# First units on unscaled input, first taps on another engine, and the second MoE's order: four edits in a two-block network

## The chip, the cores and the metric

The kernel runs on one core of a Trainium2 chip. A core has five engines with their own instruction streams: TensorE (PE, matrix products and transposes into PSUM, eight banks of 128 x 512 floats), VectorE (DVE), ScalarE (ACT), GpSimd (POOL) and SyncE (SP, here only transfers). They wait for each other on semaphores. Transfers from memory are issued by SP and ScalarE, one queue each, and run on 16 DMA engines. The metric is the device time of the whole kernel in microseconds (us); lower is better.

## The reference, cut to what matters

256 tokens of width 1024 pass through two blocks. The first has an even layer (a gated short convolution and window means, cross-attention, a dense SwiGLU) and an odd layer (a conformer convolution, cross-attention, a MoE of 8 experts, 2 for each token). The second has two layers, each with an attention mixer and a MoE of 4 groups of 4 experts. All is in float32.

```python
def rmsnorm(x, g):                       # before every part
    return x * rsqrt(mean(x * x, -1) + EPS) * g

def even_mixer(xn, w_in, conv_a, pool_w, pool_scale, w_out):
    h, gb, gc, u = split(xn @ w_in, 4)   # xn = rmsnorm(x, ev_norm_mix); w_in is 1024 x 2048
    y = concat([gb * depthwise_conv(gc * h, conv_a),      # 3 taps
                pool_mixer(u, pool_w, pool_scale)])       # four window means
    return y @ w_out

def conformer_conv(xn, ...):
    a, g = split(xn @ pw1_w + pw1_b, 2)
    h = depthwise_conv(a * sigmoid(g), dw_w) + dw_b       # 31 taps, 1024 channels
    return silu(layernorm(h, ln_g, ln_b)) @ pw2_w + pw2_b

def hier_moe(t, wg, bg, we, be, w_gate, w_up, w_down):
    gsel = top1(t @ wg + bg)             # one of 4 groups for each token
    # within it the 2 best of 4 experts, weighted by softmax
    # expert: silu(t @ w_gate) * (t @ w_up) @ w_down, 256 hidden
```

## The kernel before, in words

The kernel is one launch, with an instruction stream written out by hand for each engine. Activations lie with the channels on the 128 partitions, in eight chunks of 256 tokens: `h` (the running sum), `xn` (the normalised input), `memT` (the memory), `z`, `kT`, `vtok`, `att` and `sq` are reused from stage to stage. Weights stream into a ring of seven slots of 2 MB (`SLOTS`). SP issues the blocks in the order in which they are used; before each it waits until the slot's former block has been read (`free_slot`). A PSUM bank is a `Fill`: PE waits until the bank's former content was read (`open_bank`), and signals `bank_full` when it is written.

A linear layer is cut into blocks of 512 output columns and units of 256 columns: `unit` (L1483) makes 2 x 8 products of a 128 x 128 weight tile with 256 tokens, and its `middle` is work put between the two halves. `norm` describes a normalisation: ScalarE squares pairs of chunks (`squares`), VectorE adds them (`add_squares`), PE sums over the partitions (`pe_mean_squares`), ScalarE takes the root, VectorE inverts it (`inv_root`), PE spreads it over the partitions (`spread_root`) and VectorE scales `h` into `xn` (`normalise`). `busy` runs dummy products of zeros on PE. Later norms use `raw_norm`: the first two units behind the norm read `h` times the gain (`raw_pair`, `raw_unit`), and VectorE scales their results in PSUM by the root (`even`); units from the third on read `xn`. The first norm of the kernel does not.

The order at the start, which the change rewrites: SP issues the first half of x, fourteen small row transfers (gains and biases), and the first blocks; ScalarE the identity, the second half of x, the other rows, mem, constants, counts and pool weights, and then squares. PE (L2330 on) transposes x in four fills of four transposes, runs the whole first norm, transposes the rows into columns (`cols`), then the memory (four fills), and then the eight units of `ev_in` (`ev_w_in`, blocks in the order 3, 0, 2, 1). VectorE copies each fill into `h` or `memT` (L3995). `ev_out` follows (L2381).

The convolution: VectorE makes the gated product `cpad` of two chunks at a time (L4091) while PE is in the first projection, and then 31 taps for each of the eight chunks (`convolve`, L4068; the first tap is L4074, the others L4077). Chunks 0 to 3 are done in halves beside the projection, 4 to 7 behind it. PE meanwhile makes the keys and values of the second cross-attention, and then the mean over channels (`means`, L1581), with 22 dummies ahead of its last two products.

The second MoE, once for each layer (`pe_experts` L2165, `act_experts` L2969, `dve_route2` L3779, and SP from L1425): VectorE takes each token's group, PE counts the tokens of every group by products with a triangle of ones (`count_tokens`), and VectorE sorts the four groups by load. The order goes into `order2`; SP reads the four places of it into registers (`value_load`) and issues the groups' weights by them. VectorE writes the matrices by which PE gathers the tokens (L3832, `gather_ready`), and PE gathers (L2180) and starts on the first group (L1915).

The second attention of the second block (PE from L2564): `scores`, `turned` and `values` of eight pairs of heads are interleaved, and from the third pair on products of the output projection (`out_part`, L1547) are put between them.

ScalarE loads a table of functions when a function needs another table; the load stands in its stream right ahead of that function.

## Time and profile before

| what | value |
|---|---|
| median of three runs | 2224.07 us (2223.38 to 2224.77) |
| profiled execution | 2222.8 us, span 2220.7 us |
| PE busy | 2162.8 us, 97% of the span |
| VectorE busy | 726.2 us, 33% |
| ScalarE busy | 375.7 us, 17% |
| bytes read | 637 MB, 287 GB/s over the span |
| chain that ended last | PE 88%, DVE 7%, DMA 2%, ACT 1%, SP's queue 1%, issue 1% |

PE's busy share says little: products are pipelined, and dummies count as work. The chain is read backwards from the last instruction, at each step to what released it. PE has nearly all of it, in the first MoE (L1870, L2019) and in the linear layers (L1487). The shares are means over stages with different limits: the transfers move 400 GB/s and more in the middle third of the span and little in the attention stages.

### The profile page before, as it was taken

To read this page: it belongs to the slowest core of one execution; us is meant where nothing else is said; L and a number is where in the kernel's file an instruction comes from.
4 is the path that set the end of the run, shared out by engine and by line. 5 is a ranking of instruction groups with operands and counts; after the bars stand their busy time and mean duration, and the time that the engine had idled before them with its cause. 6 is when DMAs were issued, how large, how long until landed. Compare 5 with 4: busy or idle time off the path is not lost.

```text
span 2220.7 us, 31976 instructions
## 1 busy us (share of the span) xinstructions
PE 2162.8 (97%) x13490; PEld 1258.0 (57%) x13490; DVE 726.2 (33%) x1627; ACT 375.7 (17%) x790; POOL 1.2 (0%) x9
## 2 busy tenths in 40 slices
PE   7999999999999999999999999999999999989998
PEld 6877888888588434333333333333577533867533
DVE  4486221229958301010101011101244312465312
ACT  2102100001122211011111011110213311244312
POOL 0000000000000000000000000000000000000000
PEclk9999999999999999999999999999999999999999
DMA  9698246384439799999999999999820499700696
GB/s 337 217 368 327 76 179 238 114 282 155 152 139 372 290 389 374 409 412 408 413 404 410 408 411 409 410 409 409 325 97 1 193 409 387 266 1 1 269 409 255
DMA packets 213708, 640.38 MB, mean 288 GB/s; under 512 B 14619, under 2 KB 30513, under 8 KB 199217
## 3 DMA queue, kind: packets, MB, share of 16 engines
q1 hardware_dynamic: 210908, 633.97, 74.0%
q10 hardware_dynamic: 2645, 4.23, 0.6%
q8 instruction: 112, 1.84, 0.3%
q14 instruction: 43, 0.35, 0.0%
HBM read 637.11 MB, written 1.05 MB: 287 GB/s over the span
## 4 chain that ended last, share of the span: by engine, by line
PE 88%; DVE 7%; DMA 2%; ACT 1%; SPq 1%; issue 1%; ACTq 0%; DVEq 0%
PE bank L1870 21%; PE bank L1487 15%; PE bank L2019 10%; PE bank L1793 7%; PE bank L1915 4%; PE bank L1807 3%; PE bank L1566 3%; DVE att L4077 3%; PE bank L1969 3%; PE bank L1907 3%; PE bank L1555 2%; PE bank L2088 1%; PE bank L1502 1%; PE bank L1982 1%; DVE att L3679 1%; PE bank L2005 1%
## 5 line engine op out<-in xcount | busy, mean ns | idle before, releaser
L1870 PE MATMUL bank<-ring,xn 128*32 128x512 f32 (+1 forms) x3424 | 441.6, 593 | 0.1
L1487 PE MATMUL bank<-xn,ring 128*128 128x256 f32 x1408 | 310.0, 381 | 0.8 <-ACT xn L3100 0.8
L1870 PEld LDWEIGHTS bank<-ring,xn 128*32 128x32 f32 (+1 forms) x3424 | 133.1, 114 | 283.0 <-issue 281.2
L1487 PEld LDWEIGHTS bank<-xn,ring 128*128 128x128 f32 x1408 | 267.8, 191 | 38.7 <-issue 2.5
L2019 PE MATMUL bank<-ring,att 128*32 128x512 f32 x1824 | 201.0, 593 | 1.3 <-ACT att L2878 1.3
L3594 DVE TENSOR_TENSOR sq<-att,bank 32x512 f32<-32x512 f32 (+1 forms) x65 | 44.6, 686 | 392.9 <-ACT att L2889 391.5
L1793 PE MATMUL bank<-xn,ring 128*128 128x256 f32 x640 | 138.9, 379 | 0.0
L2019 PEld LDWEIGHTS bank<-ring,att 128*32 128x32 f32 x1824 | 58.9, 110 | 135.1 <-issue 135.1
L1793 PEld LDWEIGHTS bank<-xn,ring 128*128 128x128 f32 x640 | 121.6, 190 | 16.5
L2889 ACT ACTIVATE att<-bank 64x512 f32<-64x512 f32 (+1 forms) x115 | 67.8, 590 | 348.5 <-PE bank L1870 283.5
L2878 ACT COPY att<-bank 128x384 f32<-128x384 f32 (+1 forms) x72 | 31.4, 436 | 487.5 <-PE bank L2005 334.1
L3679 DVE SCALAR_TENSOR_TENSOR att<-ring,cs,att 128x512 f32<-128x512 f32 x133 | 100.0, 752 | 4.7
L4077 DVE SCALAR_TENSOR_TENSOR att<-z,cols,att 128x256 f32<-128x256 f32 x240 | 95.5, 480 | 0.1
L1915 PE MATMUL bank<-ring,xn 128*32 128x512 f32 x768 | 84.8, 593 | 1.5 <-DMA ring<-moe_w_up 1.1
L1807 PE MATMUL bank<-att,ring 128*128 128x256 f32 x320 | 69.9, 379 | 0.0
L1907 PE MATMUL bank<-ring,att 128*64 128x512 f32 x304 | 67.4, 593 | 2.2 <-DMA ring<-od_moe_down 1.6
L3586 DVE TENSOR_TENSOR sq<-att,bank 64x512 f32<-64x512 f32 x21 | 14.5, 692 | 163.5 <-ACT att L2889 163.5
L1807 PEld LDWEIGHTS bank<-att,ring 128*128 128x128 f32 x320 | 60.4, 190 | 8.0
L1870 PE MATMUL bank<-z,xn 128*32 128x512 f32 (+1 forms) x448 | 61.4, 593 | 0.6 <-ACT xn L2929 0.6
L3572 DVE TENSOR_TENSOR att<-att,bank 128x256 f32<-128x256 f32 x22 | 9.3, 421 | 152.9 <-ACT att L2869 152.9
L1555 PE MATMUL bank<-xn,ring 128*128 128x256 f32 x256 | 57.8, 381 | 0.2 <-ACT xn L2828 0.2
L1915 PEld LDWEIGHTS bank<-ring,xn 128*32 128x32 f32 x768 | 26.4, 110 | 53.0 <-issue 52.1
(442 smaller groups left out, 2199.1 us busy)
## 6 DMA issues: line engine op xcount, KB each, us to landing
ring<-od_moe_gu SPq DMA_DIRECT2D x196, 1024.0 KB, 15.0
ring<-od_moe_down SPq DMA_DIRECT2D x49, 2048.0 KB, 16.4
ring<-ada_w SPq DMA_DIRECT2D x24, 2048.0 KB, 8.0
ring<-moe_w_gate SPq DMA_DIRECT2D x32, 1024.0 KB, 18.2
ring<-moe_w_up SPq DMA_DIRECT2D x32, 1024.0 KB, 18.0
ring<-moe_w_down SPq DMA_DIRECT2D x16, 2048.0 KB, 21.0
z<-od_moe_gu SPq DMA_DIRECT2D x28, 1024.0 KB, 13.8
ring<-ev_w_in SPq DMA_DIRECT2D x10, 2048.0 KB, 19.6
```

The source lines that it names most:

```text
L1487: mm = nc.tensor.matmul(ps[:, c * T:(c + 1) * T], kblk(b)[:, k, u * T + c * P:u * T + (c + 1) * P], x[:, k, :], start=k == 0, stop=k == KD ...
L1555: mm = nc.tensor.matmul(PSB[f.b][:, c * T:(c + 1) * T], kblk(b)[:, k, u * T + c * P:u * T + (c + 1) * P], mixed[:, k, :], start=k == 0 and ...
L1566: mm = nc.tensor.matmul(ps[:, 0:n], x[:, k, c * P:(c + 1) * P], kblk(b)[:, k, c0:c0 + n], start=k == 0, stop=k == KD - 1)
L1793: mm = nc.tensor.matmul(ps[:, half * T:(half + 1) * T], kblk(b)[:, k, j * P:(j + 1) * P], src[:, k, :], start=k == 0, stop=k == KD - 1)
L1807: mm = nc.tensor.matmul(PSB[st.y[m // 2].b][:, m % 2 * T:(m % 2 + 1) * T], rblk(x.down)[:, j, m * P:(m + 1) * P], hid[:, s % 2, j, :], sta ...
L1870: mm = nc.tensor.matmul(PSB[r.fill.b][j * w:(j + 1) * w, :], xn[:, k, st.at + at:st.at + at + w], rows_[:, half, c * WBLK:(c + 1) * WBLK], ...
L1907: low, high = [nc.tensor.matmul(PSB[f.b][half * HP:(half + 1) * HP, :], hid[:, s % 2, j, 0:HP], rblk(x.down)[:, j, half * 512:(half + 1) * ...
L1915: return nc.tensor.matmul(PSB[f.b][j * QP:(j + 1) * QP, :], src[:, k, at:at + QP], eblk(b)[:, k], start=k == 0, stop=k == KD - 1)
L2019: return nc.tensor.matmul(PSB[f.b][t * QP:(t + 1) * QP, :], hid[:, x.c % 2, j, at:at + QP], rblk(x.down)[:, j, half * 512:(half + 1) * 512 ...
L2889: nc.scalar.activation(to, PSB[r.fill.b][rows_, :], ACT.Silu).then_inc(sg_ready, 1)
L3679: ins = nc.vector.scalar_tensor_tensor(y, w[:, k, :], cs[:, k:k + 1], y, ALU.mult, ALU.add)
L4077: ins = nc.vector.scalar_tensor_tensor(y, x, w, y, ALU.mult, ALU.add)
```

## The change

There are five groups of edits. (1) At the start SP issues both halves of x, then the row of the first gain, then the first half block and the second half block of the first projection with semaphores of their own, and only then the rows. PE runs ten dummies, transposes the gain's row and the tokens, runs ten more dummies and starts the projection: units 0 and 1 read `memT`, into which VectorE writes `h` times the gain, and the norm's sums and its root lie between. The rows are transposed between the halves of unit 1, the memory behind it. The memory's mean squares move from behind unit 1 to behind unit 3, its root from unit 3 to unit 5. The memory's tokens lie in `kT` and the counts in `vtok`, as `memT` and `z` are in use. ScalarE squares before it issues mem, the constants, the counts and the pool weights. (2) In the convolution the first taps of chunks 2 to 7 are activations on ScalarE. (3) Five dummy activations load a table ahead of the place that needs it, and a sixth stands at the kernel's start. (4) In the second MoE each register is loaded only ahead of its group's first block; the sort takes the largest keys with one maximum instruction, reads the counts from PSUM, and writes the order before the slots. (5) In the second attention the first chunk of the output projection stands ahead of the fifth pair's scores.

```diff
@@ the plan: banks and the first norm
-        turn_fills = [fill_turn((h_ready, count(h_ready, 1) + 1)) for _ in range(4)]
-        norm_ev = norm(4)
-        col_fills = [fill_turn((cols_ready, i + 1)) for i in range(2)]
-        turn_fills += [fill_turn((h_ready, count(h_ready, 1) + 1)) for _ in range(4)]
+        turn_fills = [fill(bank, (h_ready, count(h_ready, 1) + 1)) for bank in (4, 6, 2, 3)]
+        mix_col_fill = fill(1, (cols_ready, 1))
+        norm_ev = raw_norm(4, memT, 5)
+        col_fills = [fill(bank, (cols_ready, i + 2)) for i, bank in enumerate((6, 4))]
+        turn_fills += [fill(bank, (h_ready, count(h_ready, 1) + 1)) for bank in (6, 4, 6, 4)]
+        turn_at[0] = 3
...
@@ SP
-            sp.dma_start(x_tok[:, 0, :], A["x"][0][0:P, :]).then_inc(tokens_landed, 16)
+            for c in range(TC):
+                sp.dma_start(x_tok[:, c, :], A["x"][0][c * P:(c + 1) * P, :]).then_inc(tokens_landed, 16)
+            sp.dma_start(*MIX_ROW).then_inc(mix_row_landed, 16)
+            first_at = A_W * EV_BLOCKS[0]
+            for u, landing in enumerate((first_unit_landed, slot_landed[blocks[0].slot])):
+                dst, src = col_load(A["ev_w_in"][0], first_at + u * T, T, u * T)(blocks[0])
+                sp.dma_start(dst, src).then_inc(landing, 16)
             for dst, src in SMALL[:ROWS_BY_SP]:
                 sp.dma_start(dst, src).then_inc(rows_landed, 16)
-            for i in range(SLOTS):
+            for i in range(1, SLOTS):
                 load(i)
...
                     if i == st.blocks_begin:
                         sp.wait_ge(order_ready, st.route.order + 1)
-                        group = [sp.value_load(order2[0:1, st.l * EG + g:st.l * EG + g + 1], min_val=0, max_val=EG - 1)
-                                 for g in range(EG)]
+                    if i >= st.blocks_begin and blocks[i].group == len(group):
+                        place = st.l * EG + len(group)
+                        group.append(sp.value_load(order2[0:1, place:place + 1], min_val=0, max_val=EG - 1))
                     free_slot(i)
@@ PE, the start
+            pe.wait_ge(ones_set, 3)
+            for _ in range(10):
+                nc.tensor.matmul(PSB[IDLE_BANK], no_bits, zero_row, start=True, stop=True)
             pe.wait_ge(ident_landed, 16)
-            pe.wait_ge(ones_set, 3)
+            pe.wait_ge(mix_row_landed, 16)
+            nc.tensor.transpose(open_bank(mix_col_fill)[:, 0:KD], rows[0:KD, 0, :], ident[0:KD, 0:KD])\
+                .then_inc(bank_full[mix_col_fill.b], 1)
             pe.wait_ge(tokens_landed, 32)
...
             for i in range(4):
                 turn_tokens(i, turn_fills[i])
-            pe_norm(norm_ev)
-            pe.wait_ge(rows_landed, 16 * N_ROWS)
...
-            pe.wait_ge(mem_landed, 16)
-            for i in range(4, 8):
-                turn_tokens(i, turn_fills[i])
+            def turn_rows():
+                pe.wait_ge(rows_landed, 16 * N_ROWS)
...
+            for _ in range(10):
+                nc.tensor.matmul(PSB[IDLE_BANK], no_bits, zero_row, start=True, stop=True)
             for i, (b, u, f) in enumerate(ev_in.units):
-                if u == 0:
+                if i == 0:
+                    pe.wait_ge(first_unit_landed, 16)
+                elif i == 1 or u == 0:
                     landed(b)
-                unit(b, u, f, xn, normed(norm_ev) if i == 0 else None)
                 if i == 1:
+                    unit(b, u, f, norm_ev.raw, None, turn_rows)
+                    pe.wait_ge(mem_landed, 16)
+                    for j in range(4, 8):
+                        turn_tokens(j, turn_fills[j])
+                else:
+                    raw_unit(norm_ev, i, b, u, f)
+                if i == 3:
                     pe_mean_squares(norm_mem, 0)
-                if i == 3:
+                if i == 5:
                     spread_root(norm_mem)
@@ PE, the second attention
             for i, u in enumerate(pairs_[2:], 2):
+                if i == 2:
+                    out_part(od2.out, 0, 1, mixed_at)
                 if i + 2 < len(pairs_):
                     scores(pairs_[i + 2])
-                out_part(od2.out, 0, i - 1, mixed_at)
+                if i > 2:
+                    out_part(od2.out, 0, i - 1, mixed_at)
@@ ScalarE
+            def load_table(of):
+                nc.scalar.activation(unread, ones[:, 0:1], of)
...
             def act_experts(st, begin):
+                load_table(ACT.Sqrt)
                 squares(st.norm, h)
...
-            act.dma_start(x_tok[:, 1, :], A["x"][0][P:T, :]).then_inc(tokens_landed, 16)
+            act.wait_ge(ones_set, 1)
+            nc.scalar.activation(roots[:, 2, 0:TC], ones[:, 0:TC], ACT.Sqrt)
             for dst, src in SMALL[ROWS_BY_SP:]:
                 act.dma_start(dst, src).then_inc(rows_landed, 16)
+            squares(norm_ev, h)
             act.dma_start(m_tok, A["mem"][0].rearrange("(c p) d -> p c d", p=P)).then_inc(mem_landed, 16)
             act.dma_start(const[:, P:], consts_dram[:, P:]).then_inc(const_landed, 16)
             for dst, src in EARLY:
                 act.dma_start(dst, src).then_inc(small_landed, 16)
-            squares(norm_ev, h)
             root(norm_ev)
+            copy_unit(ev_in, lambda i: z[:, 4 * EV_BLOCKS[0]:4 * EV_BLOCKS[0] + 2, :], 0, of=norm_ev)
...
             root(norm_od)
+            load_table(ACT.Sigmoid)
...
+                if i:
+                    act.wait_ge(glu_ready, 2 * i + 2)
+                    for k in (2 * i, 2 * i + 1):
+                        nc.scalar.activation(conv_y[:, k, :], cpad[:, k, 0:T], ACT.Identity, scale=col("od_dw_w", k),
+                                             bias=col("od_dw_b", k)).then_inc(first_taps, 1)
             act_memory_kv(kv1)
+            load_table(ACT.Sqrt)
...
+            load_table(ACT.Sqrt)
             squares(norm_moe, h)
@@ VectorE, the second MoE's route
+                step(nc.vector.memset(g_no_key, -1.0))
...
-                nc.vector.tensor_copy(kT[:, 7, 0:(TC + 1) * EG], full(f)[:, 0:(TC + 1) * EG]).then_inc(bank_free[f.b], 1)
-                freed(f)
-                chain(nc.vector.scalar_tensor_tensor(g_slot_of, g_slot_of, 1.0, chosen, ALU.add, ALU.mult))
+                sorted_slots = full(f)[:, 0:TC * EG].rearrange("p (c g) -> p c g", c=TC)
+                sorted_tokens = PSB[f.b][:, TC * EG:(TC + 1) * EG]
...
-                chain(nc.vector.tensor_tensor(g_key, g_tokens, group_tie, ALU.add))
-                chain(nc.vector.tensor_tensor(g_above, ... ALU.is_gt))
-                chain(nc.vector.tensor_reduce(g_rank, g_above, AX.X, ALU.add))
-                chain(nc.vector.tensor_tensor(g_ith, g_rank ..., numbers ..., ALU.is_equal))
+                chain(nc.vector.tensor_tensor(g_key, sorted_tokens, group_tie, ALU.add))
+                chain(nc.vector.max(g_sorted, g_keys))
+                chain(nc.vector.tensor_tensor(g_ith, g_key ..., g_sorted[:, 0:EG] ..., ALU.is_equal))
                 chain(nc.vector.tensor_tensor(g_above, g_ith, numbers.unsqueeze(1).to_broadcast(square), ALU.mult))
                 chain(nc.vector.tensor_reduce(g_order, g_above, AX.X, ALU.add))
                 nc.vector.tensor_copy(order2[0:1, layer * EG:(layer + 1) * EG], g_order[0:1]).then_inc(order_ready, 1)
+                chain(nc.vector.scalar_tensor_tensor(g_slot_of, sorted_slots, 1.0, chosen, ALU.add, ALU.mult))
...
+                nc.vector.tensor_copy(g_tokens, sorted_tokens).then_inc(bank_free[f.b], 1)
+                freed(f)
@@ VectorE, the start and the convolution
+            nc.vector.tensor_copy(col("ev_norm_mix", 0, KD), full(mix_col_fill)[:, 0:KD]).then_inc(cols_ready, 1)
+            dve.wait_ge(cols_ready, 1)
             for i in range(4):
                 turned_tokens(i, turn_fills[i])
-
-            normalise(norm_ev, vec("ev_norm_mix"), given=(cols_ready, 2))
+                raw_pair(norm_ev, vec("ev_norm_mix"), i)
+            normalise_raw(norm_ev, ev_in.units[0][2])
+            even(ev_in.units[1][2])
...
+                        if j == 0 and k >= 2:
+                            continue
                         if j == 0:
                             ins = nc.vector.tensor_scalar(y, x, w, col("od_dw_b", k), ALU.mult, ALU.add)
                         else:
-                            after(tap[k])
+                            if j == 1 and k >= 2:
+                                dve.wait_ge(first_taps, k - 1)
+                            else:
+                                after(tap[k])
```

## Rows read from the trace of the kernel before

**Rows 1.** timeline of the start: start us, us, engine, line, operation, count [idle before]

```profile
6.23 3.65 PE L2334 MATMUL bank<-const,z 128*128 128x128 f32 x16 [6.23 <-DMA z<-x]
...
7.36 0.69 DVE L3995 COPY h<-bank 128x512 f32<-128x512 f32 x1 [7.36 <-PE bank L2334]
7.80 0.85 ACTq L3046 DMA_DIRECT2D z<-mem  x1
...
9.67 2.38 PE L1597 MATMUL bank<-zeros 128*128 128x512 bf16 x10
...
12.94 2.14 DVE L3332 TENSOR_TENSOR sq<-sq 128x512 f32<-128x512 f32 x3 [2.33 <-ACT sq L2700]
...
24.24 2.82 PE L2334 MATMUL bank<-const,z 128*128 128x128 f32 x12 [3.67 <-DVE xn L3407]
```

**Rows 2.** chain that ended last, in order of time: start us, us, what

```profile
27.06 15.46 PE bank L1487 x64
42.52 0.79 PE bank L1613 x8
43.30 13.92 PE bank L1487 x64
...
86.80 13.81 PE bank L2381 x64
...
554.54 0.65 DVE att L4074 x2
...
2004.77 0.87 PE bank L1734 x8
```

**Rows 3.** stretches: us, busy PE, PEld, DVE, ACT, POOL; clock, DMA share, GB/s

```profile
730.00:740.00 10.00, 9.44 (x90) 4.10 (x93) 4.57 (x28) 0.64 (x2) 0.00 (x0) 1.00 0.17 44
900.00:1000.00 100.00, 99.45 (x762) 34.43 (x761) 11.94 (x23) 10.20 (x20) 0.00 (x0) 1.00 1.02 411
```

**Rows 4.** stretches, PE alone: busy, granted clock, DMA share, GB/s

```profile
6.23:7.09 0.86, 0.86 (x4) 1.00 0.72 116
24.00:25.00 1.00, 0.76 (x4) 0.50 1.06 379
```

**Rows 5.** timeline of the convolution's end

```profile
597.77 4.91 PE L1597 MATMUL bank<-zeros 128*128 128x512 bf16 x22
...
603.00 1.13 PE L1589 MATMUL bank<-att,mean_of 128*128 128x256 f32 x4 [0.32 <-DVE att L4077]
```

**Rows 6.** timeline of another norm that works on unscaled input

```profile
478.89 0.62 DVE L3341 TENSOR_SCALAR kT<-h,cols 128x256 f32<-128x256 f32 x2
```

**Rows 7.** transfers from 1907 to 1911, all packets

```profile
DMA packets 1361, 1.40 MB, mean 350 GB/s; under 512 B 0, under 2 KB 1360, under 8 KB 1360
```

**Rows 8.** transfers from 0 to 60: issue, count, size, us to landing

```profile
z<-mem ACTq DMA_DIRECT2D x1, 1024.0 KB, 10.0
```

**Rows 9.** timeline of the first layer's route in the second MoE

```profile
1745.03 0.17 DVE L3810 COPY kT<-bank 128x12 f32<-128x12 f32 x1 [0.72 <-PE bank L2153]
...
1746.67 0.16 DVE L3823 CAST order<-kT 1x4 int32<-1x4 f32 x1
...
1749.24 0.96 SPq L1382 DMA_DIRECT2D ring<-moe_w_gate  x2
...
1762.17 10.08 PE L1915 MATMUL bank<-ring,xn 128*32 128x512 f32 x92 [1.06 <-DMA ring<-moe_w_up]
```

**Rows 10.** timeline of the second layer's route

```profile
2062.73 1.28 ACT L2715 ACT_TABLE_LOAD   x1
...
2063.34 0.16 DVE L3308 TENSOR_SCALAR roots<-bank 128x2 f32<-128x2 f32 x1 [1.62 <-PE bank L1613]
...
2064.03 0.20 ACT L2715 ACTIVATE roots<-roots 128x2 f32<-128x2 f32 x1
...
2085.96 14.37 PE L1915 MATMUL bank<-ring,xn 128*32 128x512 f32 x132 [0.16 <-issue]
```

**Rows 11.** timeline of PE behind the fifth pair's scores

```profile
1997.82 0.30 PE L1734 MATMUL bank<-const,memT 128*128 128x128 f32 x1 [0.94 <-DVE att L4252]
```

48 lines of the change are left out of this document (27 added, 21 removed).

## The prediction, made before the changed kernel ran

> **What bounds the kernel now.** I read the page's chain of waits first: PE holds most of it, so time can be won only where PE stands still or does work that is not the result. Then I read the same chain in order of time and looked for places where another engine holds it. Four of them are touched. At the start PE transposes the tokens from 6.23 [rows 1], the chain goes on through squares, sums, a root, columns and the scaling of xn on VectorE, twelve transposes of the memory follow, and the first projection unit starts only at 27.06 [rows 2]. In the convolution VectorE's taps hold the chain to the end. In each second MoE stage a sort on VectorE, the weights' transfer and the gather stand between router and experts. Last I asked for the long first MoE with the table of stretches: from 900 to 1000 the transfers run at 411 GB/s and PE is busy for 99.45 of 100 us, but from 730 to 740 the DMA engines are 17% busy [rows 3]. So that stream starts when PE frees slots, and whatever comes off before 730 moves it as a whole.
>
> **The start, the term that decides.** The projection is linear in x, so units 0 and 1 now take x times the gain and are scaled afterwards; PE need not wait for the root. Both halves of x lie on SP's queue, then a 4 KB row, then two half blocks. PE began at 6.23 on the landing of x [rows 1]; the bytes ahead of it are the same, the row is small, and I keep 6.2.
>
> The 16 transposes took 3.65, 0.228 each [rows 1]. The twelve of the memory took 0.235 each, at a granted clock of 0.50 [rows 1, 4]; eight later ones took 0.109 each [rows 2]. The column says 1.00 at 6.23 [rows 4], but by their pace the first ones went at the lower level, 1.2 GHz. PE had done nothing before them. The ten dummies behind them took 0.24 each [rows 1], as the 22 of the convolution, 0.22 [rows 5], so the clock had risen by then. Now PE runs ten dummies from about 1.2; at the lower level, 0.45 each, they last until about 5.7, close to the landing of x. I take the upper level from there: 16 transposes in 1.75, done at 8.0, ten more dummies to 10.2.
>
> VectorE is then slower than PE: a copy of 0.69 [rows 1], two products of 0.31 [rows 6], and 0.05 between, 1.36 per pair of chunks. The first copy starts at 6.9, the last product ends at 12.4, the three sums of 2.14 [rows 1] end at 14.6; ScalarE's squares run beside the copies. Unit 0 reads a half block, 1.05 MB in 1 KB rows. A stretch of such packets ran at 350 GB/s [rows 7], so 3.0 behind x: landed at 9.2, the early bound. The late one: mem, 1 MB beside other traffic, took 10.0 from issue [rows 8], and the half block is issued at about 2: 12. I take 10, near the row of its own packet size, and unit 0 starts at 10.2. Its first eight products (half of 6.96, as two units take 13.92 [rows 2]) wait for the last pair and end by 13.9. The mean squares wait for the sums, 14.6 to 15.4 (0.79 [rows 2]); the other half ends at 18.9, the spread root at 19.1, unit 1 with five row transposes in it at 26.6. The memory's transposes are paced by VectorE, one scaling of 0.7 and three copies, to 29.4. Unit 2 started at 43.30 and ev_out at 86.80, 43.5 later [rows 2]. The memory's mean squares now stand inside that, 0.8 more. So ev_out starts at 73.7: **13.1 earlier**.
>
> The Trainium skill, "DMA: Bandwidth & Descriptors", Bandwidth (Measured), gives 6.15 us for one transfer of 1 MB, twice what the row gives. By that price the first half block lands at about 12.4, unit 0's first half ends at 15.9, past the sums at 14.6, and the sum is 1.3 smaller.
>
> What moves with it: ScalarE issues mem, the constants, the counts and pool_w after the squares, from 12.5, with 0.85 for mem's, the longest [rows 1]. Four end by 15.9, the variance comes at 15.6, and the root is wanted at 18.9, so it is covered. Mem lands at 22.5 by the 10.0 of rows 8 and is wanted at 26.6. The column copies and the Silu stand behind unit 0's copy, where ScalarE waits anyway. Unit 1 wants all rows at 22.6; they lie behind both half blocks (6.0) and land at about 15. VectorE starts its pool work later against the units, but PE wants that after unit 6. SP issues four more transfers at the front; what they push back, block 1, is wanted at 29.4.
>
> **Convolution.** Six first taps go to ScalarE. Two of them lie beside the first projection, which PE sets. The other four are two pairs of 0.65 [rows 2]: VectorE ends 1.3 earlier. But ahead of the last two means PE runs 22 dummies, from 597.77 for 4.91, to 602.68, and waited only 0.32 for the taps [rows 5]; nothing in the change shortens these. PE is late next. Bounds 0 and 1.3, and I take **0.3**.
>
> **Tables loaded ahead.** Six loads move into idle time of ScalarE. A load costs only where it ends after the value it serves. In the second layer's route the variance is ready at 2063.50, the load holds the root to 2064.03 [rows 10]: 0.5. Elsewhere no load stands on the chain; PE's sums or VectorE end later. Bounds 0 and 1.28 for each, and I take **0.5** in all. The Trainium skill, "ScalarE: Activation LUTs", What ACT_TABLE_LOAD costs, adds a drain of 1.38 us to a load; here the root starts 0.02 after the load ends [rows 10]. By the page's price this term would be 1.9.
>
> **Sort and registers.** From the sort's result at 1745.03 to the order's copy at 1746.67 are nine operations, 0.2 apart [rows 9]. Afterwards there are six: no evacuation, one maximum instead of compare and reduce, the slots behind the order. The order comes 0.6 earlier and the gather 0.4, since the slots are still ahead of it. The maximum's price is not in the trace: these small operations take 0.16 to 0.17, and a wide one's 0.69 [rows 1] would take the gain away. I take 0.2, as its tile is small. SP issues the first weights 2.4 after the order, with four register loads between [rows 9]. No row shows one: 0 to 0.6 each, and since nothing else stands in the gap I take 0.6. So in layer 0 the weights come 2.4 earlier. PE waited 1.06 for them, from 1761.11 to 1762.17 [rows 9]; now its own gather ends at 1760.7 and the weights land at 1759.8. PE is late next: **1.4** (0.6 if a register load costs nothing). The later registers are read between transfers that queue anyway. In layer 1 PE did not wait for weights (0.16 of issue [rows 10]), so only the gather's **0.4** counts.
>
> **First projection chunk.** It fills PE's wait ahead of the fifth scores. But behind those PE waits 0.94 for a VectorE chain that began earlier [rows 11]. The scores come some 0.1 later, and VectorE reads them after that chain. I take 0 (bounds -0.1 and 0.9).
>
> **Sum.** 13.1 + 0.3 + 0.5 + 1.4 + 0.4 = 15.7. The profiled execution took 2222.8 (span 2220.7 and 2.1 around it), so 2207.1. The median of the three runs is 1.3 above it: **2208.4**.
>
> **Rivals.** The clock stays low at the start. For it: after 3.67 without work PE ran at 0.50 [rows 1, 4], units 0 and 1 lost 1.54 against the next two [rows 2], and PE again has pauses. Against it: they are shorter. The transposes then take 3.65, unit 0 starts at 12.1, unit 2 at 31.7, the start gives 10.8, and a further stretch at the lower level takes up to 3: 2210.7 to 2214. The Trainium skill, "TensorE: Matmul & The Clock Gate", Part 1, holds that an idle array is at the lower clock; the 0.228 above agrees, the clock column does not, and by that rule the first dummies run low too.
>
> The first MoE's stream sets its own end. At 411 GB/s it is full [rows 3]; if its start hung on something fixed, the first 13.4 would be lost inside it and 2.3 remain: 2221.8. Against it: the empty engines at 730 to 740.
>
> Slower: mem starves behind the weights. Its issue moves from 7.80 [rows 1] to 12.5, behind a queue of full blocks, and PE waits in order for it before unit 2, so each us that it lands after 26.6 is a us. From a landing at about 42 all the gain is gone. If it had to wait for all seven blocks of the ring, 14.7 MB at the 379 GB/s of rows 4, 39 us, it landed near 51 and the kernel took about 2233. Against it: the 10.0 of rows 8, taken beside the same traffic.
>
> **From cases to numbers.** Forecast 0.55 (2206 to 2210.5), low clock 0.25, several terms missing at once (2214 to 2219) 0.08, stream 0.07, mem 0.05. The three runs lie within 0.7 of their median; 0.2%, 4.4 us, is about what a measurement here can tell from no change. Faster 0.88, same 0.07, slower 0.05. Range 2205.5 to 2215: down by the upper bounds of the small terms (1.0 for the taps, 0.9 for the chunk, 0.8 for a root that comes sooner), up through the low clock.
>
> **What would show it.** Right: transposes of about 0.11 at 6.2, unit 0 at about 10, unit 2 near 29, ev_out near 74; the last two means still behind 22 dummies; the first experts of layer 0 without a DMA wait. Wrong: transposes of 0.23, a PE wait on a half block or on mem, a first MoE that ends less than 12 earlier.

## The result, and the profile after

The changed kernel took 2204.73 us (2204.61 to 2205.95), the kernel before on the same chip 2223.73 (2221.98 to 2224.77): a ratio of 0.9917, with a 95% interval of 0.9902 to 0.9933. That is 19.0 faster. The prediction said 2208.4, 15.7 below the 2224.07 of the first three runs of the kernel before, with 2205.5 to 2215 as the range: the right way, and the result lies 0.8 below the range's end. The profiled execution took 2204.68, its span 2202.9; PE is busy for 2156.9 of it (98%), VectorE for 726.7, ScalarE for 378.9. The engines do what they did before; what went is PE's waiting and some of its slow work.

The timeline of PE at the start, after the change (start, duration, engine, line, operation, idle time before it and what ended it). It answers to [rows 1, 2].

```profile
1.28 4.45 PE L2342 MATMUL bank<-zeros 128*128 128x512 bf16 x10 [1.28 <-POOL mean_of L1476]
6.84 0.20 PE L2345 MATMUL bank<-const,att 8*128 8x8 f32 x1 [1.11 <-DMA att<-ev_norm_mix]
6.97 1.97 PE L2354 MATMUL bank<-const,z 128*128 128x128 f32 x16
8.77 2.32 PE L2372 MATMUL bank<-zeros 128*128 128x512 bf16 x10
10.93 3.62 PE L1502 MATMUL bank<-memT,ring 128*128 128x256 f32 x16
14.93 1.05 PE L1628 MATMUL bank<-mean_of,sq 128*128 128x1 f32 x8 [0.39 <-DVE sq L3380]
...
29.74 13.98 PE L1502 MATMUL bank<-xn,ring 128*128 128x256 f32 x64
```

And from its chain in order of time, the first projection's end:

```profile
74.19 13.81 PE bank L2410 x64
```

Ten dummies at 0.45 each run until 5.73; then PE waits 1.11 for the gain's row, not for x. The sixteen transposes take 1.97 where they took 3.65, the sums wait only 0.39 for VectorE, unit 2 starts at 29.7 and ev_out at 74.2.

The same four places further on: the convolution's end, the two routes of the second MoE, and the fifth pair's scores.

```profile
585.18 4.91 PE L1612 MATMUL bank<-zeros 128*128 128x512 bf16 x22
589.93 1.03 PE L1604 MATMUL bank<-att,mean_of 128*128 128x256 f32 x4
...
1731.48 0.16 DVE L3869 CAST order<-kT 1x4 int32<-1x4 f32 x1
1732.40 0.96 SPq L1390 DMA_DIRECT2D ring<-moe_w_gate  x2
...
1746.06 3.21 PE L1930 MATMUL bank<-ring,xn 128*32 128x512 f32 x28
...
1977.95 1.10 PE L1570 MATMUL bank<-xn,ring 128*128 128x256 f32 x4 [1.21 <-ACT xn L2864]
1982.76 0.30 PE L1749 MATMUL bank<-const,memT 128*128 128x128 f32 x1 [1.35 <-DVE att L4310]
...
2048.27 0.16 DVE L3356 TENSOR_SCALAR roots<-bank 128x2 f32<-128x2 f32 x1 [1.62 <-PE bank L1628]
2048.46 0.20 ACT L2751 ACTIVATE roots<-roots 128x2 f32<-128x2 f32 x1 [0.81 <-DVE roots L3356]
2052.16 1.67 PE L1612 MATMUL bank<-zeros 128*128 128x512 bf16 x7
2055.34 8.85 PE L2195 MATMUL bank<-z,vtok 128*128 128x320 f32 x32 [1.51 <-issue]
```

The means still start right behind 22 dummies. In the first layer's route the first weights leave 0.92 after the order (2.57 before, [rows 9]), and the first group starts without a wait for them. The root starts 0.03 after the variance; its table was loaded long before. In the second layer the seven dummies take 1.67 and the gather 8.85. In the kernel before, [rows 10] show that route but not these two; they are

```profile
2067.72 2.88 PE L1597 MATMUL bank<-zeros 128*128 128x512 bf16 x7
...
2071.31 10.60 PE L2180 MATMUL bank<-z,vtok 128*128 128x320 f32 x32 [0.71 <-issue]
```

For the same products that is 1.2 more, in which PE would have waited anyway, and 1.75. The table of stretches of the kernel before (us; PE busy, products; granted clock, DMA share, GB/s) says why, and shows a second such place, at 1686:

```profile
1685.70:1689.30 3.60, 3.59 (x20) 0.53 0.00 0
2068.00:2074.00 6.00, 5.29 (x12) 0.50 0.09 26
```

The changed kernel at the same work, and at one place where it is the slower one (1968):

```profile
1672.60:1674.60 2.00, 1.99 (x20) 1.00 0.00 0
1968.30:1971.00 2.70, 2.70 (x17) 0.52 0.00 0
2052.00:2064.00 12.00, 10.49 (x42) 1.00 0.71 274
```

Twenty products of the scores took 3.59 at a clock near 0.50 (1.2 GHz) before, and 1.99 at 1.00 (2.4 GHz) after, though nothing near them was edited. The lead of the changed kernel, read as the difference of the two start times at the same instruction, tells where the time came from:

| up to | start before, after | lead there | predicted for the step | measured |
|---|---|---|---|---|
| ev_out | 86.80, 74.19 | 12.61 | 13.1 | 12.6 |
| last two means of the convolution | 603.00, 589.93 | 13.07 | 0.3 | 0.5 |
| end of the first MoE (transposes ahead of its last product) | 1572.14, 1560.62 | 11.52 | 0 | -1.6 |
| means behind the first unit of the second block | 1591.09, 1577.99 | 13.10 | 0 | +1.6 |
| transposes behind the scores at 1686 | 1689.28, 1674.57 | 14.71 | 0 | +1.6 |
| gather, first layer | 1748.38, 1733.39 | 14.99 | 0.4 | 0.3 |
| groups, first layer | 1789.07, 1772.45 | 16.62 | 1.0 | 1.6 |
| second attention, transposes | 1987.70, 1972.64 | 15.06 | 0 | -1.6 |
| transposes behind the fifth scores | 1997.82, 1982.76 | 15.06 | 0 | 0.0 |
| counts, second layer | 2066.61, 2051.05 | 15.56 | 0.5 | 0.5 |
| end of the gather, second layer | 2081.84, 2064.12 | 17.72 | 0.4 | 2.2 |
| last sums | 2212.68, 2194.91 | 17.77 | 0 | 0.0 |

The steps that the prediction priced came to 15.9 instead of 15.7 (of the second layer's 2.2 its gather's 0.4). The other 1.9 of the 17.8 is where the prediction put nothing: 1.75 in that gather, and four differences of 1.6 either way that nearly cancel. In three of these five the granted clock differs. The table sets one execution of each kernel beside the other, so what differs from execution to execution stands in it too. The experiments ask whether such stretches belong to the edits.

### The profile page after: what moved, and what is told of

The parts are those of the page before. It is cut to its first block, busy times and chain, and to the rows that moved or that the text cites. A ratio compares the mean times of both kernels' runs of the same rounds, so it can differ in the third digit from the quotient of the medians.

```text
span 2202.9 us, 32009 instructions
## 1 busy us (share of the span) xinstructions
PE 2156.9 (98%) x13494; PEld 1250.4 (57%) x13494; DVE 726.7 (33%) x1629; ACT 378.9 (17%) x801; POOL 1.2 (0%) x9
## 4 chain that ended last, share of the span: by engine, by line
PE 89%; DVE 4%; DMA 2%; SPq 2%; ACT 1%; issue 1%; DVEq 0%; ACTq 0%
PE bank L1885 20%; PE bank L1502 16%; PE bank L2034 10%; PE bank L1808 7%; PE bank L1930 4%; PE bank L1581 4%; PE bank L1822 3%; PE bank L1984 3%; PE bank L1570 3%; PE bank L1922 2%; SPq L1390 2%; PE bank L2103 1%; DVE att L3727 1%; PE bank L1517 1%; PE bank L1997 1%; DMA ring<-od_moe_gu 1%
## 5 line engine op out<-in xcount | busy, mean ns | idle before, releaser
L1502 PE MATMUL bank<-xn,ring 128*128 128x256 f32 x1344 | 294.5, 379 | 0.8 <-ACT xn L3147 0.8
L1502 PEld LDWEIGHTS bank<-xn,ring 128*128 128x128 f32 x1344 | 254.4, 190 | 36.5 <-issue 2.5
L1808 PE MATMUL bank<-xn,ring 128*128 128x256 f32 x640 | 139.0, 379 | 0.0
L1808 PEld LDWEIGHTS bank<-xn,ring 128*128 128x128 f32 x640 | 121.6, 190 | 16.5
L1570 PE MATMUL bank<-xn,ring 128*128 128x256 f32 x256 | 57.9, 381 | 1.4 <-ACT xn L2864 1.4
L2736 ACT ACTIVATE sq<-h 128x512 f32<-128x512 f32 x44 | 26.8, 627 | 177.4 <-DVE h L3475 81.0
```

The source lines that it names most:

```text
L1502: mm = nc.tensor.matmul(ps[:, c * T:(c + 1) * T], kblk(b)[:, k, u * T + c * P:u * T + (c + 1) * P], x[:, k, :], start=k == 0, stop=k == KD ...
L1570: mm = nc.tensor.matmul(PSB[f.b][:, c * T:(c + 1) * T], kblk(b)[:, k, u * T + c * P:u * T + (c + 1) * P], mixed[:, k, :], start=k == 0 and ...
L1808: mm = nc.tensor.matmul(ps[:, half * T:(half + 1) * T], kblk(b)[:, k, j * P:(j + 1) * P], src[:, k, :], start=k == 0, stop=k == KD - 1)
```

## The experiments

**Whose are the low-clock stretches?** Theory A: they come and go with the moment and the execution. Theory B: the edits took their causes away. Runs of five kinds tell them apart: the start's edits alone, all but these, the changed kernel with more dummies, and both kernels unedited once more (the changed one twice).

The start alone (e1) is group (1) of the change on the kernel before; its core:

```diff
-        norm_ev = norm(4)
+        norm_ev = raw_norm(4, memT, 5)
...
-            pe_norm(norm_ev)
...
+                    unit(b, u, f, norm_ev.raw, None, turn_rows)
```

> The start's edits alone, on the kernel before. Theory A (the terms add, and stretches at the lower clock further on come and go with the moment at which PE reaches them): ev_out begins 12.6 earlier, the convolution's means wait 0.3 for VectorE again, no table or sort is saved; total 12.6 less, 2211.1, moved by up to 3 either way by low-clock stretches that need not lie at 1686 and 2068. Theory B (the edits themselves took the causes of the low-clock stretches at 1686 and 2068 away; the sort and the tables are not in this kernel): both stretches are still there, 13 earlier, none near 1968, and the total is 2211.1 within 0.5.

Measured: 2210.91 (2209.03 to 2212.58) against 2222.37 for the kernel before, 11.5 less. ev_out starts at 73.98. Low-clock stretches lie at 1568, 1674, in the second layer's route at 2056, and at the end. The stretch at 1674 lies at the work of the one at 1686, earlier by the start; but 11.5 is not 12.6, and e6 below says why.

All but the start (e2) is groups (2) to (5) on the kernel before; of each a line:

```diff
+                                             bias=col("od_dw_b", k)).then_inc(first_taps, 1)
...
+                load_table(ACT.Sqrt)
...
+                chain(nc.vector.max(g_sorted, g_keys))
...
+                    out_part(od2.out, 0, 1, mixed_at)
```

> Taps, tables, MoE2 order and registers and the chunk, without the start's edits. The terms measured in the changed kernel are 0.46 (taps) + 0.5 (tables) + 1.5 to 2.0 (first layer of the second MoE) + 0.4 (second layer), 3.1 on 2223.7: 2220.6. Theory A: that sum, moved by up to 3 either way by the low clock; the start's two stretches at 0.50 stay (units 0 and 1 slow). Theory B: the stretch at 2068 is gone (1.75 more), the one at 1686, where nothing near was edited, stays: 2218.8.

Measured: 2218.29 (2216.33 to 2220.41), 4.1 less than before. No low clock in the second layer's route (the gather takes 8.85), as theory B has it; but none at 1686 either, one at 1707 and one at 1983 instead, as theory A has it. 11.5 and 4.1 add up to 15.6.

The changed kernel, a little later (e3):

```diff
-            for _ in range(10):
+            for _ in range(20):
                 nc.tensor.matmul(PSB[IDLE_BANK], no_bits, zero_row, start=True, stop=True)
             for i, (b, u, f) in enumerate(ev_in.units):
```

> The changed kernel with 20 instead of 10 dummies ahead of unit 0: all of PE's work from there on is a little later (10 times 0.23, less the 0.39 that the sums wait for VectorE: 1.9), nothing else is edited. Theory B: the low-clock stretches lie where they lay (after the first MoE at about 1570, at about 1970, at the end), 1.9 later, and the total is 2206.6. Theory A: one or more of them is gone, or another has come, at 1686, 1968 or 2068 in the old count, and the total is 2205 to 2209, off from 2206.6 by the price of such a stretch, 1.3 to 1.8.

Measured: 2207.27 (2205.92 to 2210.16). ev_out is 1.43 later than in the changed kernel; a stretch has come at 1673, where the changed kernel's first profile had none. That the delay brought it is not shown: e5 and e16 below have other stretches with nothing edited.

Nothing edited at all (e5, e6, and e16, whose expectation stands with its group below):

> The changed kernel once more, nothing edited: whether the low-clock stretches belong to the code. Theory A1 (they depend on the moment, and the moment on small differences of one execution): another execution has another set of them further on than the start, not the three at 1569, 1968 and 2197; the times spread over 2203 to 2210 and their median is 2205.5 to 2207. Theory A2 (they depend on the moment, and one code reaches each place at one moment): the same three at the same places and 2204.7 within 0.7.

Measured: 2206.53 (2205.39 to 2208.09), with low-clock stretches at 1571, 1694, 1984, 2025 and the end. That at 1968 is gone, three others have come: theory A1.

```profile
1694.00:1701.00 7.00, 7.00 (x30) 0.54 0.00 1
1984.00:1988.00 4.00, 4.00 (x24) 0.59 0.00 0
```

> The kernel before once more, nothing edited. Theory A1: the two stretches of the start are there again, and from 1500 on the others (1583, 1685, 2068) are not all at their places; where they differ, the time differs by 1.3 to 1.8 for each. Theory A2 and theory B: 1583, 1685, 2068 and the end again, 2222.8 within 0.7.

Measured: 2221.01 in one execution, with stretches at 1582, 1704, 1759, 1991 and 2066. The start differs too, in PE's timeline:

```profile
9.58 3.48 PE L1597 MATMUL bank<-zeros 128*128 128x512 bf16 x10
...
25.36 13.98 PE L1487 MATMUL bank<-xn,ring 128*128 128x256 f32 x64
```

In this view units 0 and 1 take 13.98 here and 15.67 in the first profile, and begin 1.5 earlier (25.36 against 26.85); what ran slowly instead are the ten dummies (3.48, against 2.38 in [rows 1]), and nobody waits for these. ev_out starts at 83.62 instead of 86.80. With e2, e10, e11 and e14 there are six executions of the old start: ev_out at 86.80, 83.62, 85.28, 86.47, 85.12 and 85.13, on average 85.4. There are eight of the new start as it is in the changed kernel (with e1, e7, e9, e13 and e15): 74.19, 73.88, 73.63, 73.98, 74.99, 75.15, 74.09 and 73.70, on average 74.2. The difference is 11.2, near the 11.5 that e1's time measured. The prediction's row was the slowest of the six.

**The start's dummies and the row.** Without the ten dummies at the front (e4):

```diff
             pe.wait_ge(ones_set, 3)
-            for _ in range(10):
-                nc.tensor.matmul(PSB[IDLE_BANK], no_bits, zero_row, start=True, stop=True)
             pe.wait_ge(ident_landed, 16)
```

> The changed kernel without the ten dummies that PE runs from 1.28 to 5.7. The prediction's theory (what PE did before sets the clock's level): the sixteen transposes take 3.65 instead of 1.97, the second ten dummies begin 1.7 later, and 1.7 to 2.3 of the start's gain is gone: 2206.4 to 2207.0. Rival: the transposes take 3.65, but VectorE at 1.26 a pair is the slower one and hides all but the first pair's 0.4: 2205.2. Second rival: the upper level needs no work before it and the transposes stay at 0.12: 2204.7.

```profile
6.44 3.67 PE L2352 MATMUL bank<-const,z 128*128 128x128 f32 x16
9.90 3.06 PE L2370 MATMUL bank<-zeros 128*128 128x512 bf16 x10
```

The transposes take 3.67 again, and ev_out starts at 75.41, 1.22 later than in the changed kernel. That is less than the first theory's 1.7, since the sums no longer wait 0.39 for VectorE, and more than its rival's 0.4. But one execution does not show that the missing dummies did it. The kernels of e7 and e9 below have the changed kernel's start, dummies included, and there the sixteen transposes took 3.67 and 3.57 all the same. In e9:

```profile
6.98 3.57 PE L2354 MATMUL bank<-const,z 128*128 128x128 f32 x16
```

In the changed kernel's profile the same dummies ran until 5.73 and the same transposes began at 6.97, and they took 1.97. Without work ahead of them the transposes were slow in all seven executions (six of the old start, and e4), behind ten dummies in two of nine (eight of the new start, and e3). So the dummies often bring the upper level, but not always; in e7 and e9 ev_out came at 74.99 and 75.15, 1.1 and 1.2 behind the other six's 73.9. The time of e4, 2209.54 (2206.64 to 2211.82), is 4.8 above the result; the other 3.6 lie behind ev_out, with low-clock stretches at 1697 and 1974, and are not shown to come from the edit.

The row behind the first transposes (e8):

```diff
-            pe.wait_ge(mix_row_landed, 16)
-            nc.tensor.transpose(open_bank(mix_col_fill)[:, 0:KD], ...
             for i in range(4):
                 turn_tokens(i, turn_fills[i])
+                if i == 0:
+                    pe.wait_ge(mix_row_landed, 16)
+                    nc.tensor.transpose(open_bank(mix_col_fill)[:, 0:KD], ...
```

> The changed kernel with the transpose of the gain's row behind the first four transposes of x, so that PE begins on the landing of x and not on that of the row (6.84 in the changed kernel, 0.74 later than the transposes' 6.23 before). If the row was what held the start back, transposes begin at 6.1 to 6.2, the sums end 0.6 to 0.7 earlier and ev_out begins at 73.4, the total is 0.6 less before what the low clock does. If x lands as late as the row in the changed kernel's order of issue, the transposes begin at 6.7 to 6.9 and nothing is gained.

```profile
6.13 1.09 PE L2351 MATMUL bank<-const,z 128*128 128x128 f32 x4 [0.40 <-DMA z<-x]
7.31 1.53 PE L2351 MATMUL bank<-const,z 128*128 128x128 f32 x12
...
14.54 1.05 PE L1628 MATMUL bank<-mean_of,sq 128*128 128x1 f32 x8
```

PE begins at 6.13, on the landing of x; but the first four transposes take 1.09, 0.27 each, and the next twelve 0.13 each, so at 6.13 PE was still at the lower level; and the column's copy now stands between VectorE's first copy and its products. The sums begin 0.39 earlier than in the changed kernel's first profile (ev_out 73.80), of the 0.7 by which PE began earlier. Even that is not shown to come from the edit: with nothing edited, the row came at 6.52 in e5 and at 6.28 in e16, the sums at 14.61 and 14.37, and ev_out at 73.88 and 73.63. The time, 2204.18 (2202.13 to 2205.38), is below that of the changed kernel in the same round (e5, 2206.53), by more than the start can give; the same step in e12 below brought no gain.

**Registers.** All four ahead of the first group (e7):

```diff
-                    if i >= st.blocks_begin and blocks[i].group == len(group):
-                        group.append(sp.value_load(...))
+                        group = [sp.value_load(...) for g in range(EG)]
```

> The changed kernel, but all four registers are loaded ahead of the first group's weights, as before; the sort stays new. The prediction's theory (0.55 for each load, three of them between order and weights; PE late next without them): in each layer the first weights leave 1.65 later. In the first layer they land 0.9 after PE is ready, so 0.9 is lost; in the second the prediction expected nothing, since PE did not wait there. Total 0.9 on the changed kernel. Rival: in the second layer the route is now as early as in the first, weights are wanted as early, and 0.8 is lost there too: 1.7. Second rival (a register load costs nothing): no change.

```profile
1735.66 0.96 SPq L1390 DMA_DIRECT2D ring<-moe_w_gate  x2
1748.74 20.34 PE L1929 MATMUL bank<-ring,xn 128*32 128x512 f32 x160 [1.01 <-DMA ring<-moe_w_up]
...
2074.84 7.48 PE L1929 MATMUL bank<-ring,xn 128*32 128x512 f32 x52 [1.66 <-DMA ring<-moe_w_up]
```

The first weights leave 2.57 after the order (1733.09) instead of 0.92: three more loads, 0.55 each. PE waits 1.01 for weights in the first layer and 1.66 in the second. From the gather to the first group it is 13.75 and 14.40, against 12.67 and 12.71 in the changed kernel: 1.1 and 1.7 lost, the rival's pair of layers at a higher price. More is lost behind the waits: from 1748.7 to 1755.2 the granted clock is 0.53, and the first group's 160 products take 20.34, where the changed kernel took 17.37, so that this layer loses 4.0 in all. Such a fall does not always come: behind the kernel before's wait of 1.06 the 160 products took 17.37 in the first profile and 18.79 in e6. The time is 2210.27 (2206.64 to 2212.57).

**The second layer's route.** Which edit took the low clock away? The changed kernel without its table load there (e9):

```diff
             def act_experts(st, begin):
-                load_table(ACT.Sqrt)
                 squares(st.norm, h)
```

On the kernel before, the tables alone (e10), here one of them, and the sort with the registers alone (e11), here its core:

```diff
             def act_experts(st, begin):
+                load_table(ACT.Sqrt)
```

```diff
-                chain(nc.vector.tensor_reduce(g_rank, g_above, AX.X, ALU.add))
+                chain(nc.vector.max(g_sorted, g_keys))
...
+                        group.append(sp.value_load(order2[0:1, place:place + 1], min_val=0, max_val=EG - 1))
```

> The changed kernel without the table load ahead of the squares of the second MoE's norms (the load stands ahead of the root again, as before). Where the low-clock stretch in the second layer's route comes from: three executions with the old route (two of the kernel before, one of the start alone) have it at the sort, six without have not (one of the six has one 20 later). Theory T (the wait for the late root is what the clock falls after): the stretch is back at about 2053, the gather of 32 products takes about 10.6 instead of 8.85, and the second layer's route costs 0.5 + 1.75 = 2.2 more. Theory S (the sort): the gather stays at 8.85 and only the 0.5 of the table is lost. Theory A1 alone (chance): either.

> The kernel before with the table loads ahead of the squares of the norms and ahead of the sigmoids alone; start, taps, sort, registers and chunk as before. Theory T: the second layer's root comes 0.5 sooner, no low-clock stretch at about 2066, gather 8.85: 2.2 less than before, 2220.2. Theory S: the stretch is there, gather about 10.6, 0.5 less than before, 2221.9. The start's stretches and the wandering ones as in the kernel before in both.

> The kernel before with the new sort and the registers loaded singly alone. The prediction's terms: in the first layer 0.4 at the gather and 1.0 at the first weights (PE late next), in the second 0.4 at the gather. Theory T: the low-clock stretch in the second layer's route is still there (gather about 10.6), 1.8 to 2.3 less than before in all: 2220.3. Theory S: the stretch is gone, gather 8.85, another 1.75 less: 2218.5.

The gathers of the second layer, of e9:

```profile
2057.41 10.98 PE L2195 MATMUL bank<-z,vtok 128*128 128x320 f32 x32 [0.64 <-issue]
```

of e10 and e11:

```profile
2070.22 10.54 PE L2181 MATMUL bank<-z,vtok 128*128 128x320 f32 x32 [1.92 <-issue]
```

```profile
2068.27 11.03 PE L2182 MATMUL bank<-z,vtok 128*128 128x320 f32 x32 [0.73 <-issue]
```

All three are slow: neither theory T nor theory S, it takes both edits. With the late root, PE waits 0.53 for the logits and the clock is low already in the dummies (2.53 in e9); with the long sort alone, the dummies take 1.67 and the clock falls behind the wait of 1.92. The old route, or half of it, was slow in all six executions; with both edits (the changed kernel, e2 to e5, e7, e8, e12, e16) none was. Times: 2209.42 for e9; 2222.50 and 2219.45 for e10 and e11 against 2222.52, where 2220.2 and 2220.3 would have been theory T's. The tables alone gain nothing that can be measured, not even the 0.5 of the root; the sort with the registers gains 3.1.

A wait's length does not settle it, though. In the first layer of e10 the wait is the same 1.92, behind the same seven dummies of 1.67, and the gather is fast:

```profile
1747.87 8.85 PE L2181 MATMUL bank<-z,vtok 128*128 128x320 f32 x32 [1.92 <-issue]
```

So it was in the first layer of the kernel before, of e1 and of e6 too (8.85 behind 1.92 or 1.93). What sets the two layers apart is not shown.

What is left is whether the second layer's waits have a part in it. They are filled with dummies in e9's kernel (e13), ahead of the last four transposes and of the counts:

```diff
+                    if i == 3 and idle is not None:
+                        busy(idle, 2)
...
+                busy(st.norm.idle, 1)
```

> The kernel of e9 (the changed kernel with the second MoE's root as late as before) with two dummies in PE's wait of 0.53 behind the late root and one in the wait of 0.38 ahead of the counts. Theory W (the clock falls after PE's waits): no low-clock stretch at the second layer's sort, the seven dummies take 1.67 and the gather 8.85. Rival (the stretch hangs on something else that the late root or the sort moves): gather 10.5 to 11.0, as in e9.

```profile
2051.16 1.67 PE L1612 MATMUL bank<-zeros 128*128 128x512 bf16 x7
2054.34 8.85 PE L2198 MATMUL bank<-z,vtok 128*128 128x320 f32 x32 [1.50 <-issue]
```

In e10's kernel (e14) they are filled ahead of the gather:

```diff
-                busy(st.norm.idle, 7)
+                busy(st.norm.idle, 13)
```

> The kernel of e10 (tables alone on the kernel before, old sort) with 13 instead of 7 dummies ahead of the gather, so that PE's wait of 1.92 there shrinks to about 0.5. Theory W: the gather takes 8.85 in the second layer instead of 10.54. Rival: it stays at 10.5.

```profile
2070.86 8.85 PE L2181 MATMUL bank<-z,vtok 128*128 128x320 f32 x32 [0.62 <-issue]
...
2085.64 6.95 PE L1916 MATMUL bank<-ring,xn 128*32 128x512 f32 x46 [2.04 <-DMA ring<-moe_w_up]
```

And in the changed kernel the wait there is made longer (e15):

```diff
-                busy(st.norm.idle, 7)
```

> The changed kernel without the seven dummies ahead of the gather, in both layers: the wait of 1.51 ahead of the gather becomes 3.1. Theory W: the low-clock stretch is back, the gather takes 10.5 or more in the second layer and perhaps in the first, and 1.7 to 3.5 is lost. Rival (the waits of PE are not what counts): both gathers stay at 8.85 and nothing is lost.

```profile
1730.20 10.25 PE L2194 MATMUL bank<-z,vtok 128*128 128x320 f32 x32 [3.03 <-issue]
...
2052.20 11.37 PE L2194 MATMUL bank<-z,vtok 128*128 128x320 f32 x32 [3.03 <-issue]
```

Theory W holds in all three, each a single execution. The dummies bring 8.85 back with the root as late, and with the sort as long, as they were; without the seven dummies both layers are slow, 10.25 and 11.37. e14 shows one thing more: with the fast gather and the old four register loads, PE then waits 2.04 for the first group's weights. So the second layer's 2.2 is not one edit's: tables and sort give the clock back, and the single loads keep the weights from taking the gain. (Single executions took 2203.91, 2223.30 and 2203.86. e15 loses 1.4 and 2.5 at its gathers and yet its time is below all fourteen of the changed kernel; its other stretches fell elsewhere, none at 1570, so these three times decide nothing.)

The changed kernel a third time (e16):

> The changed kernel a third time, nothing edited. By theory A1 (the wandering stretches differ from execution to execution): median 2205 to 2207, runs between 2203 and 2210, no low-clock stretch at the start and none in the second layer's route, and the first MoE's end has one again. If the first four runs were typical: 2204.7 within 0.5.

Measured: 2206.26 (2205.83 to 2207.66), stretches at 1571, 1694, 1970 and the end. All executions of the changed kernel together have a median of 2206.2 (2204.6 to 2208.1), all of the kernel before 2222.5 (2219.1 to 2226.3): 16.3 apart. The 2204.73 of the result lies 1.5 below the one, its 2223.73 1.2 above the other.

**An attempt at a faster version** (e12), with the row behind, fewer dummies ahead of the means, and dummies in the waits at the first MoE's end:

```diff
-                        busy(conv.idle, 22)
+                        busy(conv.idle, 20)
+                if st is moe1[-1] and s >= N1 - 2:
+                    for _ in range(3):
+                        nc.tensor.matmul(open_bank(st.out[1]), no_bits, zero_row, ...)
...
+                if st is moe1[-1]:
+                    for _ in range(3):
+                        nc.tensor.matmul(open_bank(st.out[1]), no_bits, zero_row, ...)
                 for f in st.y:
                     pe.wait_ge(*f.freed)
...
+            busy(twin.idle, 4)
             shifted_unit(twin, 0, raws(twin), twin_means)
```

> An attempt at a version that beats both: the changed kernel with the gain's row transposed behind the first fill of x (0.4 in its trace), 20 instead of 22 dummies ahead of the last two means, and dummies in PE's waits at the end of the first MoE (three ahead of each of the last two down products, three ahead of the last scatter, four ahead of the first unit behind it), where all ten executions so far have a low-clock stretch. Conv: by the prediction's step (PE late next behind 22 dummies) the means come 0.45 earlier and wait for VectorE; by the other reading (the taps' 1.3 is already taken) nothing changes. First MoE's end: if the waits are what the clock falls after, the stretch at about 1570 is gone and the unit behind it takes 3.7 instead of 5.2 to 6.4, 2 to 3 less; if not, it stays and the dummies cost up to 1. Total 2202 to 2203 against about 2205.5 for the changed kernel, or 2205.

```profile
584.74 4.48 PE L1613 MATMUL bank<-zeros 128*128 128x512 bf16 x20
589.06 1.03 PE L1605 MATMUL bank<-att,mean_of 128*128 128x256 f32 x4
...
1565.84 3.94 PE L2108 MATMUL bank<-kT,memT 64*128 64x256 f32 x16
1572.76 1.82 PE L1613 MATMUL bank<-zeros 128*128 128x512 bf16 x4 [2.98 <-issue]
1574.38 4.58 PE L1518 MATMUL bank<-att,ring 128*128 128x258 f32 x16
```

The means come another 0.46 earlier (they lead the changed kernel by 0.87, ev_out by 0.41), so the 22 dummies did bound them, as the prediction's step has it. At the first MoE's end the stretch is still there, at 1572, and the four dummies ran only behind a wait of 2.98 that they were to fill, although they need nothing that was late: so that wait lies in PE's own stream ahead of them, where the code has a register read and a branch; which of these it is was not tried. The time is 2206.39 (2205.38 to 2210.35): no better than the changed kernel.

## Why the prediction was off

**The start, 13.1.** In the first profile most steps came as forecast: transposes at the upper level (1.97, not 3.65), VectorE as the slower engine, sums at 14.9 (14.6), unit 2 at 29.7 (29.4), no wait for a half block and none for mem, which landed 9.8 after its issue at 12.21. The upper level was a draw that went well, as e7 and e9 show. The row was missed: the prediction kept 6.2 because the row is small, and PE waited for it until 6.84; 0.5 of the 13.1 (in other executions it came between 6.26 and 6.81). The larger error is on the side of the kernel before: the 86.80 contains two stretches at 0.50 that other executions have only in part. Over several executions the term is 11.2 to 11.5.

**The half block's price.** PE's unit 0 began at 10.60 in e5 without a wait for it, 8.5 after its issue at 2.11; the prediction took 10. The Trainium skill, "DMA: Bandwidth & Descriptors", Bandwidth (Measured), has 6.15 for one transfer of 1 MB (issued from GpSimd, where this one is issued by SP), by which it would have landed at 12.4; the measurement differs.

**Convolution, 0.3.** Right, 0.46: PE's dummies are late next (e12).

**Tables, 0.5.** Right in size for the root: the counts came 0.5 earlier. By the drain in the Trainium skill, "ScalarE: Activation LUTs", What ACT_TABLE_LOAD costs, it would have been 1.9; the measurement differs. Missed: what PE's shorter wait does to the clock behind it.

**First layer of the second MoE, 1.4.** The steps held and 1.9 was measured. The gather came 0.4 earlier behind the counts (a wait of 1.51 instead of 1.92), a register load costs 0.55 (e7), the maximum takes 0.17, and the 1.06 for weights is gone. The additional 0.5 stands ahead of the second group, where the kernel before waited 0.32; what released it the trace does not name.

**Second layer, 0.4: the step that failed.** The prediction reasoned that PE did not wait for weights there, so only the gather's 0.4 counts. It did not wait because its gather ran at the lower clock and made it late itself; the 10.60 against the first layer's 8.85 stood in the trace of the kernel before, and the prediction did not set them side by side. With the edits the waits ahead are shorter (the 0.53 is gone, and 1.92 became 1.51), the clock stayed at 2.4 GHz, and 2.2 came instead of 0.4. That both edits are needed, and that filling the waits does the same, the runs show; why the same 1.92 left the first layer's clock up stays open. The Trainium skill, "TensorE: Matmul & The Clock Gate", A second HAM failure mode: psum-queue depth-cycling, describes a kernel whose clock swings between its two levels as PE idles for short times between groups of products, there with the PSUM banks cycled. e13 to e15 agree that short waits can bring the fall; the first layer of e10 shows that they need not.

**Chunk, 0.** Right: PE waits 1.21 for the output's rows ahead of it, and 1.35 instead of 0.94 for VectorE behind it.

**The sum.** From 2208.4 to 2204.73 it is 3.7. Of these, 2.1 are span (17.8 instead of 15.7: the second layer 1.8, the rest of the table 0.3), 0.3 lie around the span (1.8 instead of 2.1), and 1.3 were added because the median of the kernel before stood above its profiled execution; the changed kernel's median stands 0.05 above its own. With 2.2 for the second layer the forecast would have been 2206.6, inside the range and close to the 2206.2 of all fourteen executions. That the first four lie another 1.5 below that median is a draw that no edit explains. Over all executions the gain is 16.3, and that this is near 15.7 is luck: the start's 1.6 to 1.9 too much and the second layer's 1.8 too little nearly cancel.

**The rivals.** The low clock at the start did not come in the first profile, but it came in e7 and e9, two of the eight executions with that start, and cost 1.1 to 1.2 there, less than the 2.3 that the rival had for it. The first MoE's stream as its own bound: the lead shrinks from 13.1 to 11.5 at its end, but that belongs to the one profile, where PE waited for weights more often (0.78 at 918.63, which e5 and e16 do not have). In e5 and e16 the transposes of 1560.62 come at 1558.67 and 1558.79, 13.5 and 13.4 ahead of the kernel before, whose means they led by 13.4 and 13.7; so the stream took 0.3 at most. The lead of the first profile comes back within 20 us: from the products ahead of the next unit to that unit it is 6.70 before and 6.29 after, and the unit, partly at the lower clock in both, takes 6.36 before and 5.24 after. The wait inside the 6.70 and 6.29 was 2.75 and 1.09, and 2.98 in e12, in PE's own stream; what sets it stays open. Mem: never waited for.

## What to carry to other kernels

A row that is read at the lower clock is one draw: before it goes into a sum, look whether the same instructions elsewhere run at the upper level, and bound the term by both. A row at the upper level is a draw too: one start gave 1.97 and 3.57. A wait that is too short to matter by itself can still cost several times its length in the slow products behind it; ask of each removed wait what the granted clock is after it, and of each engine that "did not wait" whether it was late for such a reason. Where a short chain of steps can't be shortened, a few dummies in its waits did the same here.

## What was not expected of the hardware

- PE's clock fell behind waits of 0.53, or of 1.92, in the second layer's route, and not when three or six dummies filled them; the gather of 32 products took 8.85 or 10.5 to 11.4. Behind the same 1.92 in the first layer it stayed up in four executions.
- Behind the same ten dummies, ended at 5.73, sixteen transposes from 6.97 took 1.97 in the changed kernel and 3.57 from 6.98 in e9, whose start is the same.
- In two executions of the same kernel the low-clock stretches of the attention stages lay at different places (1968 once; 1694, 1984 and 2025 another time), each worth 1.6 to 3.2 between the two.
- A register load on SP took 0.55 (2.57 for four and the issue, 0.92 for one).
- The granted-clock column reads 1.00 for 1.3 to 5.7 of the changed kernel, where dummies take 0.45 each, twice the 0.23 of the next ten: at the very start it is the duration of the products that tells the level.
